# The sample group's attention written as a stage of its own, with part of its inputs summed in the prompt stage

### Which function is being tuned?

```python
def gla_recurrent(q, k, v, log_a, s0):
    def step(s, inp):
        qt, kt, vt, gt = inp
        s = jnp.exp(gt)[..., None] * s + kt[..., :, None] * vt[..., None, :]
        return s, jnp.einsum('bhd,bhdv->bhv', qt, s)
...
def swa_sample(q, k, v, cache_k, cache_v, sinks):
    kk = jnp.concatenate([cache_k.astype(k.dtype), k], axis=1)
    vv = jnp.concatenate([cache_v.astype(v.dtype), v], axis=1)
    ...
    s = jnp.einsum('btkgd,bskd->bkgts', qf, kk.astype(jnp.float32)) * (hd ** -0.5)
    p = sink_softmax(s, mask, sink)
    o = jnp.einsum('bkgts,bskd->btkgd', p, vv.astype(jnp.float32))
    return o.reshape(B, T, SWA_WIDTH).astype(q.dtype), kk[:, -W:], vv[:, -W:]

def layer_sample(...):
    q, k, v, log_a, gr, sq, sk, sv = mix_inputs(x, pos, g_attn, w_in, w_gate_up, b_gate)
    o_gla, s_fin = gla_recurrent(q, k, v, log_a, s_gla)
    o_swa, new_k, new_v = swa_sample(sq, sk, sv, c_k, c_v, attn_sinks)
    out = merge_and_ffn(x, o_gla, gr, o_swa, ...)
    return out, s_fin, new_k, new_v
```

### What was edited?

The sample's second part of queries, keys, gates and SWA inputs is now loaded at the start of the prompt stage, into rows of `act` that are not written yet, and GpSimd adds it there in step 0. What the two stages share stays in `sample_qk` and `sample_s`. The function `attend` goes, and `attend_sample` takes its place. In it the loads stand in another order; GpSimd doubles the keys and masks the decayed keys by sequence, both of which VectorE did; the output gates are one Silu on ScalarE in place of exponential, sum, reciprocal and product; the GLA outputs of two heads lie in the two halves of the partitions, and matmuls alternate between the halves; the state products take the 32 rows that hold a sequence instead of all 64; TensorE's order is new, with the state products between scores, turned outputs and turned probabilities; the mix ends in two halves; and the new state is stored head by head. The diff, cut to its core (functions that were only taken over without `wait(..., i, ...)` are left out):

```diff
+        low_qk = c.act[HI][0:SAMPLES, 0:5, SEQ - V0 // 5:SEQ].bitcast(F32)
+        low_s = c.act[HI][0:SAMPLES, 5:10, SEQ - (PROJ - SQ0) // 5:SEQ].bitcast(F32)
...
+            sp.dma_start(c.sample_qk[:, :], c.d.proj[SEQ:TOKENS, GA0:V0]).then_inc(samples_here, 16)
+            sp.dma_start(c.sample_s[:, :], c.d.proj[SEQ:TOKENS, SQ0:PROJ]).then_inc(samples_here, 16)
+            sp.dma_start(low_qk, sample_low(c)[:, GA0:V0].rearrange("t (k n) -> t k n", k=5)).then_inc(samples_here, 16)
+            sp.dma_start(low_s, sample_low(c)[:, SQ0:PROJ].rearrange("t (k n) -> t k n", k=5)).then_inc(samples_here, 16)
...
+            def add_samples():
+                pool.wait_ge(samples_here, 64)
+                qk, s = c.sample_qk[:, :].rearrange("t (k n) -> t k n", k=5), c.sample_s[:, :].rearrange("t (k n) -> t k n", k=5)
+                pool.tensor_tensor(qk, qk, low_qk, ALU.add).then_inc(samples_added, 1)
+                pool.tensor_tensor(s, s, low_s, ALU.add).then_inc(samples_added, 1)
...
+                if step == 0:
+                    add_samples()
...
+                if i == 2:
+                    act.wait_ge(samples_added, 2)
...
-def attend(nc, c, kind):
...
-                load_parts(GA0, V0)
-                load_parts(SQ0, SV0)
-                load(0, trig, c.d.trig, s_here, 0, HD)
-                load_parts(V0, SQ0)
-                load_parts(SV0, PROJ)
...
-                sp.dma_start(state[:], c.d.state_in.rearrange("b h d v -> d b h v")).then_inc(old_here, 16)
...
-                sp.dma_start(c.d.state_out_sample.rearrange("b h d v -> d b h v"), state[:, :, :, :]).then_inc(stored, 16)
...
-        def add_parts(eng, first, end, here):
-
-            eng.wait_ge(parts_here[first], 32)
-            eng.tensor_tensor(cur[0:T, first:end], cur[0:T, first:end], low_part[:, first:end], ALU.add).then_inc(here, 16)
...
-                else:
-                    gate_logs_in(i)
-                    gate_logs(i)
-                    output_gates(i)
-                    linear_attention(i)
-                    norms(i)
-                    gla_lo(i)
-                    keys(i)
-                    move_scores(i, range(NB))
-                    tops(i)
-                    totals(i)
-                swa_lo(i)
...
-                else:
-                    linear_attention(i)
-                    turn_linear(i)
-                    scores_of_keys(i)
-                    turn_probs(i)
-                mix(i)
-
-            loop(pe, body)
...
+GROWN_ORDER = ((0, 4, 1, 5), (2, 6, 3, 7))
+
+
+def attend_sample(nc, c):
...
+        key_banks, score_banks, prob_banks, mix_banks = (1, 3), (0, 1, 3, 0), (1, 3, 0, 1), (3, 0)
+        tokens = slice(SEQ, TOKENS)
...
+        def o_at(h):
+            return o_bank[h % 2 * T:(h % 2 + 1) * T, h // 2 * DV:(h // 2 + 1) * DV]
+
+        def grown_at(b):
+            return c.bank[:, 4 + b // 2, (b % 2) * DV:(b % 2 + 1) * DV]
...
+            sp.dma_start(trig[:, :], c.d.trig[tokens, :]).then_inc(trig_here, 16)
+            sp.dma_start(k_old[:], ck[:, 0:DEC_SEQ, :].rearrange("b t f -> t b f")).then_inc(keys_here, 16)
+            sp.dma_start(k_new[0:ROWS_OLD, :, :], ck[:, DEC_SEQ:WINDOW, :].rearrange("b t f -> t b f")).then_inc(keys_here, 16)
+            for dst, src in ((cur_v[:, :], c.d.proj[tokens, V0:R0]), (low_v, sample_low(c)[:, V0:R0])):
+                sp.dma_start(dst, src).then_inc(v_here, 16)
+            for dst, src in ((silu, c.d.proj[tokens, R0:SQ0]), (low_r, sample_low(c)[:, R0:SQ0])):
+                for a in range(2):
+                    sp.dma_start(dst[a * T:(a + 1) * T, :, :], src.rearrange("t (n a d) -> a t n d", n=2, a=2)[a]).then_inc(r_here, 16)
+            sp.dma_start(state[:], c.d.state_in.rearrange("b h d v -> d b h v")).then_inc(state_here, 16)
+            for b in range(NC):
+                rows = slice(b * DEC_SEQ, (b + 1) * DEC_SEQ)
+                sp.dma_start(v_new[ROWS_OLD:WINDOW, b, :], cur_s[rows, SV0 - SQ0:PROJ - SQ0]).then_inc(new_values_here, 16)
+            sp.wait_ge(rope_step, 6)
+            for b in range(NC):
+                rows = slice(b * DEC_SEQ, (b + 1) * DEC_SEQ)
+                sp.dma_start(k_new[ROWS_OLD:WINDOW, b, :],
+                             roped[rows, SWA_HEADS:SWA_HEADS + KV, :].rearrange("t g d -> t (g d)")).then_inc(new_keys_here, 16)
+            sp.dma_start(v_old[:], cv[:, 0:DEC_SEQ, :].rearrange("b t f -> t b f")).then_inc(values_here, 16)
+            sp.dma_start(v_new[0:ROWS_OLD, :, :], cv[:, DEC_SEQ:WINDOW, :].rearrange("b t f -> t b f")).then_inc(values_here, 16)
+            sp.wait_ge(new_keys_here, 16 * NC)
+            sp.wait_ge(keys_here, 32)
+            sp.dma_start(c.d.k_out_sample.rearrange("b t f -> t b f"), k_new[:, :, :]).then_inc(stored, 16)
+            sp.wait_ge(new_values_here, 16 * NC)
+            sp.wait_ge(values_here, 32)
+            sp.dma_start(c.d.v_out_sample.rearrange("b t f -> t b f"), v_new[:, :, :]).then_inc(stored, 16)
+            for h in range(GLA_HEADS):
+                sp.wait_ge(state_ready, 2 * h + 2)
+                sp.dma_start(c.d.state_out_sample[:, h].rearrange("b d v -> d b v"), state[:, :, h, :]).then_inc(stored, 16)
+            sp.wait_ge(stored, 16 * (2 + GLA_HEADS))
...
+            def add_low():
+                pool.wait_ge(v_here, 32)
+                pool.tensor_tensor(cur_v[:, :], cur_v[:, :], low_v, ALU.add).then_inc(v_added, 1)
+                pool.wait_ge(r_here, 64)
+                pool.tensor_tensor(silu[:, :, :], silu[:, :, :], low_r, ALU.add).then_inc(r_added, 1)
+
+            def double_keys(b):
+
+                if b == 0:
+                    pool.wait_ge(rope_step, 6)
+                    pool.wait_ge(keys_here, 32)
+                    pool.wait_ge(new_keys_here, 16 * NC)
+                if b >= 2:
+                    pool.wait_ge(k_turned, b - 1)
+                fresh = k_new[:, b, :].rearrange("t (g d) -> t g d", g=KV).unsqueeze(2).broadcast_to([P, KV, 2, HD])
+                old = k_old[:, b, :].rearrange("t (g d) -> t g d", g=KV).unsqueeze(2).broadcast_to([DEC_SEQ, KV, 2, HD])
+                pool.tensor_copy(k2[:, b % 2], fresh)
+                pool.tensor_copy(k2_old[:, b % 2], old).then_inc(k2_ready, 1)
+
+            def own_keys(h):
+                if h == 0:
+                    pool.wait_ge(ke_ready, 1)
+                    pool.wait_ge(r_added, 1)
+                if h >= 2:
+                    pool.wait_ge(grown, 2 * (h - 1))
+                pool.tensor_tensor(k_own[:, h % 2, :, :], ke[:, h * DK:(h + 1) * DK].unsqueeze(1).broadcast_to([T, NC, DK]),
+                                   own[:, :].unsqueeze(2).broadcast_to([T, NC, DK]), ALU.mult).then_inc(k_own_ready, 1)
+
...
+            rope()
+            add_low()
+            for b in range(NC):
+                double_keys(b)
+            for h in range(GLA_HEADS):
+                own_keys(h)
+            weigh()
...
+            gate_exp()
+            gate_log()
+            decays()
+            keys_turned()
+            queries()
+            output_gates()
+            squares()
+            roots()
+            score_exps()
+            gla_hi()
+            move_probs()
+            swa_hi()
...
+            def new_state(h):
+                if h == 0:
+                    dve.wait_ge(o_ready, 1)
+                    dve.wait_ge(exps_ready, 4)
+                for part in range(2):
+                    dve.wait_ge(grown, 2 * h + part + 1)
+                    for b in GROWN_ORDER[part]:
+                        last = dve.scalar_tensor_tensor(out=state[:, b, h, :], in0=state[:, b, h, :], scalar=decay[:, h, b:b + 1],
+                                                        in1=grown_at(b), op0=ALU.mult, op1=ALU.add)
+                    last.then_inc(state_ready, 1)
+
...
+            gate_in()
+            gate_mags()
+            gate_logs()
+            gates()
+            queries_turned()
+            mask_inner()
+            for b in range(NC):
+                move_keys(b)
+            move_scores()
+            tops()
+            means()
+            norms()
+            new_state(0)
+            totals()
+            new_state(1)
+            gla_lo()
+            new_state(2)
+            new_state(3)
+            swa_lo()
 
...
+            def outputs():
+
+                pe.wait_ge(inner_masked, 1)
+                pe.wait_ge(v_added, 1)
+                pe.wait_ge(state_here, 16)
+                for pair in range(2):
+                    heads = 2 * pair, 2 * pair + 1
+                    for h in heads:
+                        pe.matmul(o_at(h), inner[:, h, :], cur_v[:, h * DV:(h + 1) * DV], start=True, stop=False)
                     for n in range(NC):
-                        last = pe.matmul(out, q_spread[:, h, n * T:(n + 1) * T], state[:, n, h, :], start=False, stop=(n == NC - 1))
+                        for h in heads:
```

(192 more changed lines are left out.)

695 lines of the change are left out of this document (206 added, 489 removed).

### What did one profiled run look like?

The page is one execution under the profiler, slowest core; times in us unless marked ns, Lnnn a source line. Parts: engine busy times, 40 slices in busy tenths (PEclk is TensorE's granted clock), DMA queues, the critical chain, the costliest instruction groups (busy, mean ns, idle before and its releaser), DMA issues. The chain is left out here.

```text
span 3857.3 us, 66779 instructions
## 1 busy us (share of the span) xinstructions
PE 3632.9 (94%) x26056; PEld 3553.3 (92%) x26056; DVE 2505.0 (65%) x3157; ACT 1275.5 (33%) x1338; POOL 1846.2 (48%) x1205
## 2 busy tenths in 40 slices
PE   8999876799989999999989999999999999999995
PEld 8999855489989999999989999999999999999995
DVE  4222156435549995444448888888887888888876
ACT  4111055123334444444432333323333223333322
POOL 1111043001109899888835555554555655455551
PEclk9999988689999999999999999999999999999997
DMA  7222122354546555555558888888888888888877
GB/s 282 96 103 87 42 68 56 102 191 167 178 152 210 195 207 198 216 204 208 208 217 307 317 299 320 309 305 311 308 315 299 321 309 306 317 311 307 308 284 244
DMA packets 258994, 885.58 MB, mean 230 GB/s; under 512 B 27423, under 2 KB 109983, under 8 KB 182256
## 3 DMA queue, kind: packets, MB, share of 16 engines
q1 hardware_dynamic: 189648, 579.28, 42.7%
q0 software_dynamic: 50064, 285.56, 19.1%
q10 hardware_dynamic: 19152, 18.96, 1.5%
HBM read 818.34 MB, written 65.31 MB: 229 GB/s over the span
## 5 line engine op out<-in xcount | busy, mean ns | idle before, releaser
L2466 POOL DMA_INDIRECT fetched<-in_v,at x256 | 527.9, 2062 | 619.8 <-DVE total L2583 555.6
L2651 PE MATMUL bank<-coef_hi,act_hi 128*128 128x320 f32 x2048 | 634.4, 310 | 11.3 <-DVE coef_lo L2570 6.2
L2583 DVE SCALAR_TENSOR_TENSOR total<-fetched,coef_s,total 128x2048 f32<-128x2048 f32 x256 | 600.7, 2346 | 53.0 <-issue 44.7
L2651 PE MATMUL bank<-coef_lo,act_hi 128*128 128x320 f32 x2048 | 632.9, 309 | 0.0
L2651 PE MATMUL bank<-coef_hi,act_lo 128*128 128x320 f32 x2048 | 632.8, 309 | 0.0
L2470 POOL DMA_INDIRECT hot_s<-hot_scratch,at x256 | 416.0, 1625 | 243.5 <-DVE coef_s L2576 167.0
L100 PE MATMUL bank<-act_hi,first_hi 128*128 128x320 f32 (+1 forms) x1392 | 427.7, 307 | 16.3 <-DVE first_lo L411 10.9
L100 PE MATMUL bank<-act_hi,other_hi 128*128 128x320 f32 (+1 forms) x1408 | 429.3, 305 | 5.0 <-DVE other_lo L411 5.0
L100 PE MATMUL bank<-act_hi,other_lo 128*128 128x320 f32 (+1 forms) x1408 | 428.5, 304 | 0.0
L100 PE MATMUL bank<-act_lo,other_hi 128*128 128x320 f32 (+1 forms) x1408 | 428.0, 304 | 0.0
L100 PE MATMUL bank<-act_hi,first_lo 128*128 128x320 f32 (+1 forms) x1392 | 426.8, 307 | 0.0
(11 more groups left out here) (395 smaller groups left out, 9042.0 us busy)
## 6 DMA issues: line engine op xcount, KB each, us to landing
raw_v<-in_v SPq DMA_DIRECT2D x128, 1024.0 KB, 6.3
first_raw<-in_u_t SPq DMA_DIRECT2D x107, 1024.0 KB, 5.1
other_raw<-in_u_t SPq DMA_DIRECT2D x106, 1024.0 KB, 5.1
rt_raw<-in_u_t SPq DMA_DIRECT2D x43, 1024.0 KB, 5.0
gates_scratch<-rt_space SPq DMA_DIRECT2D x5, 4096.0 KB, 12.2
gates<-gates_scratch SPq DMA_DIRECT2D x64, 320.0 KB, 7.0
space<-in_w_in SPq DMA_DIRECT2D x7, 2496.0 KB, 9.4
other_raw<-in_w_out SPq DMA_DIRECT2D x16, 1024.0 KB, 4.8
```

The costliest lines, as they stand in the source:

```text
L2466: pool.indirect_dma_start(fetched[:, k % 2, :], None, c.d.v, bass.IndirectOffsetOnAxis(ap=at[:, s, k:k + 1], axis=0)).then_inc(fetched_her ...
L2583: dve.scalar_tensor_tensor(out=total[:, :], in0=fetched[:, k % 2, :], scalar=coef_s[:, k:k + 1], in1=total[:, :], op0=ALU.mult, op1=ALU.ad ...
L2651: last = pe.matmul(c.bank[:, 4 + m, 0:DENSE], v_chunk(a, q % 2, r, m), coef[z][:, r, :], start=(r == 0 and n == 0), stop=(r == ROWS - 1 an ...
```

### How fast was the old version?

| | before |
|---|---|
| median of 3 runs | 3862.77 us (3860.46 to 3873.78) |
| profiled execution | 3858.99 us, span 3857.3 us |
| busy share of the span | PE 94%, DVE 65%, POOL 48%, ACT 33% |
| mean granted TensorE clock | 0.969 |
| instructions | 66779 |
| 680 to 720 us: PE busy, granted clock | 32.79 of 40 us, 0.75 |
| 720 to 760 us: PE busy, granted clock | 27.95 of 40 us, 0.59 |
| 760 to 800 us: PE busy, granted clock | 30.07 of 40 us, 0.56 |
| 840 to 880 us: PE busy, granted clock | 40.00 of 40 us, 1.00 |

### What happened to the run time?

New time over old: 0.9841, so faster.

The kernel after takes 3804.68 us (median of 3 runs, 3800.97 to 3806.52) against 3862.77 us before: 58.1 us less, a ratio of 0.9841 with a 95% interval of 0.9809 to 0.9872. The profiled execution has a span of 3804.9 us against 3857.3 us, so the two profiles differ by 52.4 us. The mean granted clock is 0.973 (0.969 before), and the instructions are 66725.

What follows compares the result with a forecast made beforehand. It took the 135.0 us sample stretch as a chain of waits: 28 + 11 + 34 + 11 + 3 = 87 us, 48 less; about 3 us for the prompt stage leaves 45, so 3818 us, between 3800 and 3840.

Steps and rivals of the forecast that it cites:

- a chain of waits: Sample stage, between prompt stage and output projection merge: 135.0 us of waits, no full engine; what it loses comes off the end.
- Alternating halves doubles the rate of the small matmuls: Sample stage's outputs and mix on TensorE: alternating column halves takes outputs from 20 to 11 us, mix from 21 to 11.
- The mix, counted at 11 us: Sample stage's product with values on TensorE: alternating between column halves, 11 us instead of 21.
- The counterargument: TensorE at half clock gains nothing, GpSimd becomes the chain, sums block the prompt stage: 3873 us; slower by over 0.5%: 0.02.
- Outputs earlier: Sample stage's start: gate product at about 4 us instead of 16, outputs at 28 instead of 40, waiting for the state load.
- Updates under scores and softmax: Middle of the sample stage: state updates, 13 us in all, move under scores and softmax; 34 us counted for the stretch.
- GpSimd's masks and weighing: Middle of the sample stage: GpSimd's key masks run ahead of its weighing, counted within the 34 us.
- Three us for the prompt stage: Prompt stage: pays about 3 us for two more GpSimd sums and four loads.
- in the outputs: Sample stage's carried outputs: 11 us instead of 20 with alternating column halves.
- at the end: Last stretch of the sample stage, behind the mix: 3 us.

### Why was the prediction right, and where its sizes were off?

**The stage that was changed decides, and it was a chain of waits.** It went from 135.0 to 75.5 us; I had forecast 87. The stages behind it are the same code and took the same time in the two profiles (3067.4 us), so what the stage lost came off the end, as forecast. Other profiles of that code have 3058.5 to 3069.3 us there, so this holds to some 10 us only.

**The main cause is the alternation, and next to it the order.** Of the 59.5 us, three parts were measured by undoing each by itself in the kernel after: with the matmuls no longer alternating between the partition halves the stage took 97.5 us, so alternation gives 22.0; with the state products and updates back ahead of keys and scores it took 90.6, so the order gives 15.1; with the input sums back in the sample stage it took 82.2, so they give 6.7. That is 43.8. The other 15.7 us were not isolated. The traces show 10.0 us of other gain ahead of the outputs (they begin at 39.1 us before, at 29.1 with the sums taken back) and some 9 in the middle (52.4 us before, 43.1 with the order undone). This is more than 15.7 because the parts overlap; in part, undoing the alternation or the order also left the mix more at half clock, by some 4 us and 2.3 us. These figures are from one profile each. The whole times agree with them only within their intervals: as ratios to the kernel before, 0.9895 without the alternation, 0.9868 without the order and 0.9848 without the early sums, against 0.9841 for the whole change, each with an interval of 0.2 to 0.3% (8 to 12 us) either way. Only the first lies clear of the kernel after.

**Alternating halves doubles the rate of the small matmuls: right.** Two heads' outputs in different halves of the partitions ran 32 products in 3.67 us where 16 had taken it. The mix, counted at 11 us, took 9.2 against 21.8 with the alternation undone (of which some 4 us are the lower clock there); and done alone in the kernel before it took the mix from 21.4 to 11.5. The counterargument, that TensorE at half clock would gain nothing, is false: 11.5 us is the figure at half clock all the way. The Trainium skill's page TensorEngine Tiling (Array Packing), section Key Properties, states that different tiles can load weights and multiply in parallel, and its section Theoretical Speedup gives up to 2x where the small dimension is at most 64. The trace agrees, with 1.97 at half clock for products with 64 columns of weights (two products in 0.35 us, four in 0.355).

**Outputs earlier: right in kind, 28 us forecast, 23.2 measured.** The step that was mis-sized is the state load, which I put at landing near 28. It was issued 6.3 us into the stage and landed 16.8 us later. That it is the load which now binds is shown by TensorE's 2.5 us wait for it. Before, VectorE waited for the sample's values and summed them until 670.6, while TensorE had turned the gate input by 661.4; that held the gate product. With only the order on VectorE and ScalarE changed in the kernel before, the gate product came 8.9 us earlier in the stage, yet outputs began at 36.4 us instead of 39.1 and waited 7.1 us for loads that the shared buffer had held back to 16.4 us. So the order alone was not enough; moving the loads alone was not tried.

**Updates under scores and softmax: right, 34 us forecast for the middle, 30.5 measured.** The updates themselves cost the same 13 us of VectorE. What went is 13.6 us of standing and 8.4 us of work of TensorE. It stood 6.4 us before the turned probabilities and 5.4 before the turned outputs in the kernel before, 6.1 and 4.0 with the order undone, and not at all before either in the kernel after. The forecast left out the work: the 64 state products took 19.4 us before and 13.5 after. The change gives each of them 32 rows in place of 64 and lets them alternate between two groups of rows; which of the two saved it is not shown. I had counted GpSimd's masks and weighing as a new link of the chain; TensorE is busy in 29.2 of the 30.5 us, so they are hidden behind it.

**Three us for the prompt stage: not borne out.** The pair of profiles shows 4.8 us more (177.0 to 181.8), which looks like confirmation and is not. Three kernels without the added loads and sums have a prompt stage of 182.1 us (sums taken back), 182.4 (kernel before with the mix alternated) and 181.7 (kernel before with the gates first), and three with them 181.8, 181.5 and 181.4. The one profile of the kernel before happened to catch a short one.

**The sum missed to one side.** I forecast 45 us less; the runs show 58.1, and the stage of the profiles 59.5. The difference is a sum of small terms that all lie on one side: 4.8 at the start, 0.4 in the outputs, 3.5 in the middle, 1.8 in the mix, 1.1 at the end and 3 for the prompt stage, 14.6 in all against 59.5 - 45 = 14.5. Some luck is in the 9.2 us of the mix: the 11 us counted for it are what it takes at half clock (11.5 was measured), and it ran for about half of its time at full clock.

### What carries over to other kernels?

Where a stage is a chain of waits, look for the engine that another engine is standing behind, and put independent work into that gap; when one wait goes, look at once at what was going to end just after it, as the state load here. Where TensorE is the limit and small matmuls write at most 64 partitions each, let them alternate between the two halves of the partitions: here it doubled their rate for 32 and for 256 moving columns, and in the mix at the half clock too. A difference of 5 us in a stage that the change touches lightly is no evidence from one pair of profiles: measure the same stage in kernels that do not have the edit. And cut a stage at the same instructions in both profiles before comparing stretches.

### What did the runs show of the hardware that was not expected?

The prompt stage of the same code takes 177 or 182 us, and the two cases differ in when TensorE's granted clock rises. In the profile of the kernel before, in windows of 10 us (columns as above):

```profile
510.00:520.00 10.00, 9.41 (x42) 6.60 (x43) 7.17 (x27) 5.24 (x13) 4.37 (x3) 0.72 0.38 106
520.00:530.00 10.00, 9.63 (x50) 7.58 (x49) 6.08 (x13) 8.41 (x28) 9.37 (x9) 1.00 0.01 2
```

In the kernel before with the mix alternated, whose prompt stage is the same code and begins at 478.72 (478.00 there):

```profile
510.00:520.00 10.00, 8.38 (x32) 5.91 (x32) 6.99 (x26) 5.80 (x15) 4.01 (x3) 0.57 0.36 106
520.00:530.00 10.00, 10.00 (x36) 8.21 (x36) 6.09 (x10) 3.76 (x8) 9.54 (x8) 0.57 0.00 0
```

The first is at full clock (2.4 GHz) all through the second window and has done 50 matmuls in it, the other mostly at half clock (1.2 GHz) and has done 36, with TensorE as busy. The other profiles side with the second: from 40 to 45 us into the prompt stage the granted clock was 1.00 in the kernel before and 0.50 in all six others, with TensorE busy throughout in each, and 31 matmuls done in the one against 15 or 16 in the others. That this is the whole of the 5 us was not tested, nor why the clock rose earlier once.

The part behind the sample stage also differs between executions of the same code: 3058.5 us with the sums taken back, 3060.4 with the gates first, 3069.3 with the mix alternated in the kernel before, 3067.4 in the kernel after. That is why the whole times resolve a stage's gain of 6.7 us so badly.

The mix's products are dear for their size: with 32 columns one takes 0.115 us at full clock when they do not alternate (two in 0.23 us), half as long as an output product with 256 columns, eight times as many (0.23 us each, from 3.67 us for 16).

State products over the 32 rows that hold their sequence run in less time than over 64: 16 of them took 2.00 us in one stretch of the kernel after, where 16 took 3.72 us before. Their order also alternates between the two groups of 32 rows, so the traces do not tell whether the fewer rows or the alternation did it. It was not isolated.
